# Values of the two shared heads in a tensor of their own, ordered by head, token in chunk and chunk

## The chip, the cores and the metric

One core of one Trainium2 chip runs the whole kernel. The metric is the device time of one execution in microseconds; lower is better. Engines are called as in the profile: PE (TensorE matmul), PEld (its weight loads), DVE (VectorE), ACT (ScalarE), POOL (GpSimd) and SP (SyncE), which here only issues DMA transfers.

## What is computed

One transformer layer over 4096 tokens of width 1024. Group A is chunked attention with eight heads of 64 over nine chunks of 64 tokens. Group B is sliding-window attention: eight query heads share two key/value heads, and each chunk of 64 queries sees its own chunk and the one before. The core of group B in the reference:

```python
qc = q.reshape(nb, nc, CHUNK, hkv, g, d)
kb = gather_band(k.reshape(nb, nc, CHUNK, hkv, d), B_LEFT_CHUNKS)      # 2 chunks = 128 tokens
vb = gather_band(v.reshape(nb, nc, CHUNK, hkv, d), B_LEFT_CHUNKS)
scores = jnp.einsum('bnqhgd,bnkhd->bnhgqk', qc, kb) * (d ** -0.5)
probs = jax.nn.softmax(jnp.concatenate([scores, sink], axis=-1), axis=-1)[..., :-1]
out = jnp.einsum('bnhgqk,bnkhd->bnqhgd', probs.astype(v.dtype), vb)
```

Both groups' outputs are gated, projected, added to the input, mixed with a gated embedding and normalised.

## The kernel before

Every float32 operand is split into a high and a low part, and each product is three matmuls. The work comes in four stages, one after the other, with all intermediates in tensors in HBM:

1. **Projection** (0 to about 1140 us of the profile). Four groups of 1024 tokens. The values come last in each group: for each of four m, 128 tokens wide, four units o. A unit is put together in one of two slots of `stage_out` by ACT (L1021) and DVE (L1359), and SP stores it (`store_value`, L558 to L564). One unit holds 128 tokens and five of the ten value heads, with the two shared heads of group B the last two of an odd o. ACT takes a slot of `stage_out` again once `unit_stored` has reached `stored_before(u)` (L171), which adds up 16 for each transfer that the earlier units of that slot issued.
2. **Stage A** (to about 1620 us). Eight heads, each in eight quads of 512 tokens. ACT copies a finished quad into one of four slots of `y_a` (L1085), and SP stores it in two transfers (L705). SP also loads the next head there, and, in the last head, what stage B starts with: `bq` for both query heads of a pair (L666), `bk` (L680) and `v_b` (`load_bv`, L683 to L695). `v_b` holds, for each of the two halves s of the sequence, 32 windows of 128 tokens in the partitions, 128 floats (high and low part of 64 values) for each.
3. **Stage B** (about 1620 to 1820 us). 64 steps; each pair of steps ("a double") gives two query heads of four chunks. PE runs scores, transposes and values with lags of up to seven steps; the four groups of 16 steps are (key/value head 0, half 0), (0, 1), (1, 0), (1, 1). The double's result is copied by DVE (L1586) into one of two slots of `y_b`, and SP stores it (L761). The copy of double d waits until the store of double d-2 has landed (`by_stored`), and PE's values of double d wait for the copy of d-2 (`by_copied`).
4. **Stage C** (to the end). Output projection, gate and normalisation, 32 tiles of 128 tokens.

All transfers that matter here are issued by SP, in the order of its program, on one queue (q1). The four calls of `load_bv`: half 0 of key/value head 0 in quad 3 of the last head of stage A; half 1 of head 0 at the very end of stage A, after SP has waited for all `y_a` stores (L748); half 0 of head 1 at step 24 of stage B, and half 1 of head 1 at step 40. The `bq` blocks of the next group of steps are issued at step 3, 4, 7, 8 and so on of each group, and `b_scores` of a block waits for both of its transfers. Neighbouring windows overlap by 64 tokens, so `load_bv` reads each token twice. Its source is walked as 128 tokens, then windows, then 128 floats:

```python
ap=[[row, P], [CHUNK * row, B_HALF // CHUNK - n0], [1, P]]     # row = 10 heads * 128 floats
```

Each contiguous piece is 512 bytes. One other transfer of the kernel is of interest: `bias_q_d` (L626), 1 MB from HBM to HBM, whose source and destination are both walked as 8 heads, then 128 rows, then 256 floats.

Of the kernel before, what the change touches and what calls it, by code (L numbers as in the profile page):

```python
# [5 lines left out]
D_MODEL, SEQ, CHUNK, HEAD = 1024, 4096, 64, 64  # L6
A_HEADS, A_LEFT, REL_CLIP = 8, 8, 128
B_HEADS, B_KV = 8, 2
# [7 lines left out]
P = 128  # L16
# [6 lines left out]
V_HEADS = A_HEADS + B_KV  # L23
VP = V_HEADS // 2
VW = VP * HEAD
# [3 lines left out]
PAIRS = (("qk", 0), ("qk", 256), ("qk", 512), ("bq", 2048), ("qk", 768), ("g", 1024), ("g", 1280), ("bq", 2304), ("g", 1536),  # L29
         ("g", 1792))  # L30
# [22 lines left out]
B_HALF = SEQ // 2  # L53
# [26 lines left out]
def unit(g, kind, a=0, b=0):  # L80
    return 58 * g + {"q": 4 * a + b, "v": 40 + 4 * a + b, "k": 56 + a}[kind]
# [49 lines left out]
def is_roped(a):  # L131
    return PAIRS[a][0] == "bq"
# [36 lines left out]


def stored_before(u):  # L171
    return sum(32 if v % 58 < 40 and PAIRS[v % 58 // 4][0] == "bq" else 16 for v in range(u % 2, u, 2))


def b_unit(u):
# [21 lines left out]
def build(nc, x_blocks, x, pT, pos, w_blocks, w_values, rel_rev, sinks, w_out, w_gate, w_ple, ln_g, ln_b, rope_const, out):  # L197
# [4 lines left out]
    with ctx:  # L202
        def sem(name):
            return ctx.enter_context(nc.semaphore(name))

        def scratch(name, shape):
            return nc.dram_tensor(name, shape, f32, kind="Internal").ap()
# [3 lines left out]

        bq_d = scratch("bq_d", [B_HEADS // 2, HEAD, SEQ // TB, 2, TB // CHUNK, 2, CHUNK])
        g_d = scratch("g_d", [D_A + D_B, SEQ])
        v_d = scratch("v_d", [SEQ, V_HEADS, 2, HEAD])
        ya_d = scratch("ya_d", [A_HEADS // 2, 2, 2, HEAD, SEQ])
        yb_d = scratch("yb_d", [D_B, SEQ])
        r_d = scratch("r_d", [(A_HEADS + B_HEADS) // 2, 2, SEQ])
# [20 lines left out]
        def sb(name, shape, dt=f32):  # L238
            return stage.enter_context(nc.sbuf_tensor(name, shape, dt))
# [23 lines left out]
        stage_out = sb("stage_out", [P, 2, 2, TB])  # L263
# [41 lines left out]
        bq = sb("bq", [P, 2, 2 * B_HALF], f32r)  # L305
# [33 lines left out]
        h = [sb(f"h{i}", [P, D_MODEL]) for i in range(3)]  # L339
# [34 lines left out]
        unit_stored = [sem(f"unit_stored{i}") for i in range(2)]  # L374
# [13 lines left out]
        bk_loaded, bv_loaded = ([sem(f"{n}_loaded{i}") for i in range(2)] for n in ("bk", "bv"))  # L388
# [108 lines left out]
        def _(sp):  # L497
# [60 lines left out]
            def store_value(g, m, o):  # L558
                u = unit(g, "v", m, o)
                tok = g * GT + (1 - o // 2) * TB + m * P  # L560
                sp.wait_ge(unit_done, u + 1)
                sp.dma_start(v_d[tok:tok + P, VP * (o % 2):VP * (o % 2) + VP, :, :].rearrange("t h c d -> t (h c d)"),
                             stage_out[:, u % 2, :, :].rearrange("p a b -> p (a b)")[:, 0:2 * VW]
                             ).then_inc(unit_stored[u % 2], 16)  # L564

            def store_key(g, j):
                u = unit(g, "k", j)
# [41 lines left out]
            for g in range(GROUPS):  # L609
# [23 lines left out]
                for m in range(4):  # L633
                    if g + 1 < GROUPS:
                        load_x_block(g + 1, ("X22", "X12", "X11", "X21")[m])
                    if m == 0 and g + 1 == GROUPS:
                        sp.wait_ge(v_split, KT * GROUPS)
                        sp.wait_ge(w_split, 72 * GROUPS)
                        sp.wait_ge(bias_stored, 16)
                        load_bias(0, 0, first_loaded[0])  # L640
                        for i in range(2):
                            u = unit(g, "q", BK - 1, 2 + i)
                            sp.wait_ge(unit_stored[u % 2], stored_before(u + 2))
                        for p in range(PARTS):
                            for piece in range(2):
                                load_job(0, 0, piece, first_loaded[p], p * PART, (p + 1) * PART)
                    for o in range(4):
                        store_value(g, m, o)
# [33 lines left out]

            def load_bv(kv, s):  # L683

                row = V_HEADS * P
                n0 = 1 if s == 0 else 0
                if s == 0:
                    sp.dma_start(v_b[HEAD:P, 0, 0, :].bitcast(f32),
                                 v_d[0:CHUNK, A_HEADS + kv, :, :].rearrange("t c d -> t (c d)")).then_inc(bv_loaded[s], 16)
                first = (s * B_HALF + n0 * CHUNK - CHUNK) * row + (A_HEADS + kv) * P  # L690
                sp.dma_start(v_b[:, s, n0:B_HALF // CHUNK, :].bitcast(f32),
                             bass.AP(tensor=v_d.tensor, offset=first,
                                     ap=[[row, P], [CHUNK * row, B_HALF // CHUNK - n0], [1, P]])
                             ).then_inc(bv_loaded[s], 16)

            def stage_a(it, load_next):
                for s in range(2):
# [3 lines left out]
                    for q in range(QUADS):  # L701
# [20 lines left out]
                        if not more:  # L722
                            if q < JB:
                                load_bq(0, q, 0)
                            if q in (1, 2):
                                load_bk(0, 0, (q - 1,))
                            if q == 3:
                                load_bv(0, 0)
                            if q == QUADS - 2:
                                sp.wait_ge(scores_used, A_HEADS * NT + 1)  # L730
                                for block in range(JB):
                                    load_bq(0, block, 1)


            for i in range(2):
                sp.wait_ge(unit_stored[i], stored_before(58 * GROUPS + i))
# [16 lines left out]

            load_bk(0, 1)
            load_bv(0, 1)

            def store_yb(d):
# [41 lines left out]
            for step in range(B_ALL + B_DRAIN):  # L799
# [10 lines left out]
                if group in (1, 2) and since == 8:  # L810
                    sp.wait_ge(bvalues_done, B_UNITS * group)
                    load_bv(1, group - 1)
# [138 lines left out]
        def _(act):  # L951
# [38 lines left out]
            def rope_hi(u, rope, row):  # L990
                act.wait_ge(rope_done, rope + 1)
                act.wait_ge(unit_stored[u % 2], stored_before(u))
                act.activation(stage_out[:, u % 2, 0, :].bitcast(f32r), row, ACT.Copy).then_inc(unit_act, 1)
# [1018 lines left out]
```

## Time and profile before

| | us |
|---|---|
| runs of the kernel before | 2667.42, 2664.97, 2667.95 (median 2667.42) |
| the profiled execution | 2672.35 |
| its span | 2670.5 |
| PE busy in the span | 2504.1 (94%) |
| DVE, ACT, POOL busy | 1710.8, 1181.6, 354.6 |
| mean granted TensorE clock | 0.971 of full speed |

The span is the time from the first to the last instruction of the profiled execution; 1.85 us of its 2672.35 us lie around it. Busy times of different engines overlap, so their sum says nothing; a gap on PE in a stage where PE is busy throughout is what moves the end.

### The profile page before, as it was taken

The numbers are of one execution on the slowest core, as the hardware profiler recorded it, in microseconds if no ns is written. First come the engines' busy times: TensorE is split into PE (matmuls) and PEld (weight loads), VectorE is DVE, ScalarE is ACT, GpSimd is POOL, SyncE is SP. The second block draws the span as 40 slices with busy tenths as digits, with TensorE's granted clock in tenths as the row PEclk, the third lists the DMA queues.
The fourth block names the chain that finished last, engine by engine and source line by source line (L and its number), as shares of the span: only waits on it lengthen the run. The fifth ranks groups of instructions, "written<-read, shape, count | busy, mean of one in ns | idle before, by whom it ended". The sixth has DMA issues, their size and how long they took to land. (4 is left out here: it accounts for less than half of the span.)

```text
span 2670.5 us, 38487 instructions
## 1 busy us (share of the span) xinstructions
PE 2504.1 (94%) x13620; PEld 2178.2 (82%) x13620; DVE 1710.8 (64%) x3215; ACT 1181.6 (44%) x2406; POOL 354.6 (13%) x192
## 2 busy tenths in 40 slices
PE   6989999999999999999999999876999999999997
PEld 4778887888789877889999998865888888888886
DVE  8777788778776888378878786774343433433333
ACT  4333433343333433178878787763222222322322
POOL 0100000000000000000000000011434344343441
PEclk8999999999999999989999998988999999999998
DMA  3655365435544554566656537876444444544540
GB/s 122 190 154 148 112 201 158 129 129 188 164 120 147 180 159 107 181 198 196 207 172 205 169 111 235 263 193 185 107 122 117 109 122 118 121 117 108 124 117 24
DMA packets 359331, 402.60 MB, mean 151 GB/s; under 512 B 83576, under 2 KB 265992, under 8 KB 353416
## 3 DMA queue, kind: packets, MB, share of 16 engines
q1 hardware_dynamic: 358280, 399.78, 50.5%
q8 instruction: 91, 1.49, 0.2%
q0 software_dynamic: 896, 0.80, 0.1%
q14 instruction: 64, 0.52, 0.1%
HBM read 265.50 MB, written 136.07 MB: 150 GB/s over the span
## 5 line engine op out<-in xcount | busy, mean ns | idle before, releaser
L1611 DVE TENSOR_TENSOR y_lo<-y_raw,y_hi 128x1024 fp32r<-128x1024 f32 x32 | 39.2, 1226 | 397.7 <-ACT y_hi L1123 397.7
L924 POOL TENSOR_TENSOR y_raw<-y_two 128x512 f32<-128x512 f32 x32 | 41.2, 1287 | 1732.7 <-DMA y_two<-ya_d 1732.7
L1514 DVE CUSTOM_DVE_ANT_0 prob<-psum,bias 128x640 f32<-128x640 f32 (+4 forms) x256 | 199.2, 778 | 88.1 <-issue 87.6
L965 ACT ACTIVATE wop_hi<-w_raw 128x512 fp32r<-128x512 f32 x288 | 173.4, 621 | 158.7 <-DVE w_raw L1255 141.9
L1094 ACT ACTIVATE prob<-prob,small 128x640 f32<-128x640 f32 (+4 forms) x256 | 203.9, 797 | 65.7 <-DVE small L1514 61.7
L1713 PE MATMUL psum<-xs_lo_b,wop_hi 128*128 128x512 f32 x528 | 206.5, 391 | 0.0
L1713 PE MATMUL psum<-wo_hi,y_hi 128*128 128x512 f32 x512 | 203.2, 397 | 1.4 <-DVE wo_lo L1606 1.4
L1530 DVE TENSOR_TENSOR pt_lo<-psum,pt_hi 128x640 fp32r<-128x640 f32 (+4 forms) x256 | 199.1, 778 | 6.2 <-ACT pt_hi L1103 6.2
L1713 PE MATMUL psum<-xt_hi,wop_hi 128*128 128x512 f32 x480 | 188.9, 394 | 14.6 <-DVE wop_lo L1260 7.5
L1260 DVE TENSOR_TENSOR wop_lo<-w_raw,wop_hi 128x512 fp32r<-128x512 f32 x288 | 195.5, 684 | 8.9 <-ACT wop_hi L965 8.7
L1713 PE MATMUL psum<-wo_lo,y_hi 128*128 128x512 f32 x512 | 200.1, 391 | 0.0
L1713 PE MATMUL psum<-wo_hi,y_lo 128*128 128x512 f32 x512 | 200.0, 391 | 0.0
L1713 PE MATMUL psum<-wg_hi,hT_hi 128*128 128x512 f32 x512 | 199.4, 389 | 0.0
L1713 PE MATMUL psum<-wg_lo,hT_hi 128*128 128x512 f32 x512 | 199.4, 389 | 0.0
L1713 PE MATMUL psum<-wg_hi,hT_lo 128*128 128x512 f32 x512 | 199.3, 389 | 0.0
L1713 PE MATMUL psum<-xt_lo,wop_hi 128*128 128x512 f32 x480 | 187.7, 391 | 0.0
L1713 PE MATMUL psum<-xt_hi,wop_lo 128*128 128x512 f32 x480 | 187.6, 391 | 0.0
L1713 PE MATMUL psum<-xs_hi_a,wop_hi 128*128 128x512 f32 x352 | 141.5, 402 | 44.3 <-DVE wop_lo L1260 30.4
L1788 PE MATMUL psum<-ident,prob 128*128 128x128 f32 x1200 | 182.7, 282 | 0.3 <-DVE pt_lo L1530 0.3
L1713 PE MATMUL psum<-pt_hi,av 128*128 128x256 f32 x720 | 173.1, 268 | 6.7 <-issue 6.4
L1103 ACT ACTIVATE pt_hi<-psum 128x640 fp32r<-128x640 f32 (+4 forms) x256 | 168.1, 657 | 13.5 <-PE psum L1788 10.0
L1713 PE MATMUL psum<-pt_lo,av 128*128 128x256 f32 x720 | 171.1, 284 | 0.0
(207 smaller groups left out, 6455.7 us busy)
## 6 DMA issues: line engine op xcount, KB each, us to landing
w_raw<-in_w_blocks SPq DMA_DIRECT2D x168, 256.0 KB, 3.9
qk_d<-stage_out SPq DMA_DIRECT2D x72, 512.0 KB, 3.7
v_d<-stage_out SPq DMA_DIRECT2D x64, 320.0 KB, 2.2
bq_d<-stage_out SPq DMA_DIRECT2D x64, 256.0 KB, 4.2
g_d<-stage_out SPq DMA_DIRECT2D x64, 256.0 KB, 2.2
ya_d<-y_a SPq DMA_DIRECT2D x128, 128.0 KB, 2.6
bq<-bq_d SPq DMA_DIRECT2D x32, 512.0 KB, 5.9
y_two<-ya_d SPq DMA_DIRECT2D x32, 512.0 KB, 4.7
```

What stands on the lines that cost most here:

```text
L924: pool.tensor_tensor(y_raw[:, s, 0:KT // 2, :], two[:, :, 0, :], two[:, :, 1, :], ALU.add).then_inc(y_joined, 1)
L965: act.activation(wop_hi[:, n % W_RING, :, :], w_raw[:, i, :, :], ACT.Copy).then_inc(w_hi_done, 1)
L1094: act.activation(prob[:, r, NBW - n * P:NBW], prob[:, r, NBW - n * P:NBW], ACT.Exp, bias=a_low(r), scale=-1.0, accum_out=a_sum[:, s, t:t + ...
L1103: act.activation(pt_hi[:, (t // 2) % PT_SLOTS, e + BAND - n:e + BAND, e * P:e * P + P], src.rearrange("p (j q) -> p j q", q=P), ACT.Copy). ...
L1260: dve.tensor_tensor(wop_lo[:, n % W_RING, :, :], w_raw[:, i, :, :], wop_hi[:, n % W_RING, :, :].bitcast(f32), ALU.subtract).then_inc(w_spl ...
L1514: dve.tensor_tensor_reduce(out=prob[:, r, NBW - n * P:NBW].rearrange("p (a b) -> p a b", a=2), in0=psum[:, 0:2, 0:n * P // 2], in1=bias[:, ...
L1530: dve.tensor_tensor(pt_lo[at], src.rearrange("p (j q) -> p j q", q=P), pt_hi[at].bitcast(f32), ALU.subtract).then_inc(probsT_split, 1)
L1611: dve.tensor_tensor(y_lo[:, :, :], y_raw[:, s, :, :], y_hi[:, :, :].bitcast(f32), ALU.subtract).then_inc(y_split, 1)
L1713: return pe.matmul(dst, lhs, rhs, start=start, stop=stop)
L1788: last = pe.transpose(psum[:, b, (j % 4) * P:(j % 4) * P + P], prob[:, t % RING, NBW - (n - j) * P:NBW - (n - j - 1) * P], ident[:, :])
```

## The change

The values of group A's eight heads stay in `v_d`, whose rows get shorter (eight heads in place of ten). The values of the two shared heads go to a new tensor `bv_d`, ordered by key/value head, token in its chunk (64), chunk (64) and the 128 floats. An odd value unit is stored in three transfers in place of one: three heads of group A for 128 tokens, and two of 64 tokens each for the two shared heads. `load_bv` reads from `bv_d`, so that one partition's windows are contiguous; its source is walked as 2 chunks of a window, then 64 tokens, then windows, then 128 floats. The destination is the same.

```diff
 def stored_before(u):
-    return sum(32 if v % 58 < 40 and PAIRS[v % 58 // 4][0] == "bq" else 16 for v in range(u % 2, u, 2))
+    def stores(v):
+        v %= 58
+        if v < 40:
+            return 2 if is_roped(v // 4) else 1
+        return 3 if v < 56 and v % 2 == 1 else 1
+
+    return sum(16 * stores(v) for v in range(u % 2, u, 2))
...
-        v_d = scratch("v_d", [SEQ, V_HEADS, 2, HEAD])
+        v_d = scratch("v_d", [SEQ, A_HEADS, 2, HEAD])
+        bv_d = scratch("bv_d", [B_KV, CHUNK, SEQ // CHUNK, P])
...
-                sp.dma_start(v_d[tok:tok + P, VP * (o % 2):VP * (o % 2) + VP, :, :].rearrange("t h c d -> t (h c d)"),
-                             stage_out[:, u % 2, :, :].rearrange("p a b -> p (a b)")[:, 0:2 * VW]
-                             ).then_inc(unit_stored[u % 2], 16)
+                row = stage_out[:, u % 2, :, :].rearrange("p a b -> p (a b)")
+                if o % 2 == 0:
+                    sp.dma_start(v_d[tok:tok + P, 0:VP, :, :].rearrange("t h c d -> t (h c d)"), row[:, 0:2 * VW]
+                                 ).then_inc(unit_stored[u % 2], 16)
+                    return
+                sp.dma_start(v_d[tok:tok + P, VP:A_HEADS, :, :].rearrange("t h c d -> t (h c d)"),
+                             row[:, 0:(A_HEADS - VP) * P]).then_inc(unit_stored[u % 2], 16)
+                for c in range(2):
+                    sp.dma_start(bv_d[:, :, tok // CHUNK + c, :].rearrange("v q d -> q v d"),
+                                 row[c * CHUNK:c * CHUNK + CHUNK, (A_HEADS - VP) * P:2 * VW]
+                                 .rearrange("q (v d) -> q v d", d=P)).then_inc(unit_stored[u % 2], 16)
...
-                row = V_HEADS * P
                 n0 = 1 if s == 0 else 0
                 if s == 0:
                     sp.dma_start(v_b[HEAD:P, 0, 0, :].bitcast(f32),
-                                 v_d[0:CHUNK, A_HEADS + kv, :, :].rearrange("t c d -> t (c d)")).then_inc(bv_loaded[s], 16)
-                first = (s * B_HALF + n0 * CHUNK - CHUNK) * row + (A_HEADS + kv) * P
+                                 bv_d[kv, :, 0, :]).then_inc(bv_loaded[s], 16)
+                width = SEQ // CHUNK * P
+                first = kv * CHUNK * width + (s * (B_HALF // CHUNK) + n0 - 1) * P
                 sp.dma_start(v_b[:, s, n0:B_HALF // CHUNK, :].bitcast(f32),
-                             bass.AP(tensor=v_d.tensor, offset=first,
-                                     ap=[[row, P], [CHUNK * row, B_HALF // CHUNK - n0], [1, P]])
+                             bass.AP(tensor=bv_d.tensor, offset=first,
+                                     ap=[[P, 2], [width, CHUNK], [P, B_HALF // CHUNK - n0], [1, P]])
                              ).then_inc(bv_loaded[s], 16)
```

## Rows read from the trace of the kernel before

**Rows 1.** Page, DMA issues (KB each, median us to landing) and queue (packets, MB, share)

```profile
v_d<-stage_out SPq DMA_DIRECT2D x64, 320.0 KB, 2.2
...
v_b<-v_d SPq DMA_DIRECT2D x2, 2048.0 KB, 14.2
...
q1 hardware_dynamic: 358280, 399.78, 50.5%
```

**Rows 2.** Busy time by stage, stage B: us, each engine (instructions), PEclk, DMA share, GB/s

```profile
1620.00:1815.00 195.00, 163.34 (x1172) 149.69 (x1172) 144.06 (x244) 136.78 (x596) 12.09 (x6) 0.85 0.78 229
```

**Rows 3.** Transfers with `v_b`, the four of line L691: us to landing

```profile
DMA to landing us min/median/max: 9.8/12.4/15.5
```

**Rows 4.** Timeline of SP, end of stage A: start us, us, what

```profile
1598.13 0.59 SPq L691 DMA_DIRECT2D v_b<-v_d  x1
1601.45 14.46 SPq L705 DMA_DIRECT2D ya_d<-y_a  x6
1615.96 2.54 SPq L666 DMA_DIRECT2D bq<-bq_d  x4
...
1627.84 0.60 SPq L691 DMA_DIRECT2D v_b<-v_d  x1
```

**Rows 5.** Timeline of PE, the first scores of stage B

```profile
1620.43 0.44 PE L1713 MATMUL psum<-bk_hi,bq 128*128 128x128 f32 x1 [3.36 <-DMA bq<-bq_d]
```

**Rows 6.** Timeline of SP around the two loads inside stage B

```profile
1677.76 1.43 SPq L666 DMA_DIRECT2D bq<-bq_d  x2
...
1679.88 0.59 SPq L691 DMA_DIRECT2D v_b<-v_d  x1
1681.83 6.84 SPq L761 DMA_DIRECT2D yb_d<-y_b  x2
...
1721.35 0.59 SPq L691 DMA_DIRECT2D v_b<-v_d  x1
```

**Rows 7.** Timeline of DVE, copies of doubles into `y_b`

```profile
1652.26 1.21 DVE L1586 COPY y_b<-psum 64x1024 f32<-64x1024 f32 x1
...
1680.60 1.21 DVE L1586 COPY y_b<-psum 64x1024 f32<-64x1024 f32 x1
...
1685.29 1.21 DVE L1586 COPY y_b<-psum 64x1024 f32<-64x1024 f32 x1
...
1692.61 1.22 DVE L1586 COPY y_b<-psum 64x1024 f32<-64x1024 f32 x1 [2.49 <-DMA yb_d<-y_b]
...
1698.17 1.21 DVE L1586 COPY y_b<-psum 64x1024 f32<-64x1024 f32 x1
...
1703.88 1.21 DVE L1586 COPY y_b<-psum 64x1024 f32<-64x1024 f32 x1
...
1727.41 1.20 DVE L1586 COPY y_b<-psum 64x1024 f32<-64x1024 f32 x1
...
1735.02 1.22 DVE L1586 COPY y_b<-psum 64x1024 f32<-64x1024 f32 x1 [2.77 <-DMA yb_d<-y_b]
```

**Rows 8.** Windows (columns as in rows 2), in a load of `aq_lo` with 16 KB rows

```profile
1216.00:1218.00 2.00, 2.00 (x19) 2.00 (x18) 1.75 (x5) 2.00 (x5) 0.00 (x0) 1.00 1.01 434
```

**Rows 9.** Windows, just after DVE's wait at 1692 us

```profile
1696.00:1698.00 2.00, 2.00 (x12) 2.00 (x12) 1.13 (x2) 1.88 (x9) 0.00 (x0) 0.50 0.25 50
```

**Rows 10.** Timeline of SP: the issue of `bias_q_d`

```profile
126.51 1.34 SPq L626 DMA_DIRECT2D bias_q_d<-bias_d  x1
```

**Rows 11.** Windows (columns as in rows 2), while `bias_q_d` is under way

```profile
130.00:131.00 1.00, 1.00 (x6) 0.83 (x5) 1.00 (x3) 0.66 (x2) 0.00 (x0) 1.00 0.49 161
```

**Rows 12.** Waits from 120 to 150 us: us in total, times, longest

```profile
DVE w_raw L1255 <- DMA w_raw<-in_w_blocks: 7.0, 1, 7.0
```

**Rows 13.** Waits over the whole span: ACT for the store of a value unit

```profile
ACT stage_out L1021 <- DMA v_d<-stage_out: 31.6, 9, 16.1
```

**Rows 14.** Timeline of SP: stores of value units in the first group

```profile
267.65 7.04 SPq L562 DMA_DIRECT2D v_d<-stage_out  x4
...
281.38 7.40 SPq L562 DMA_DIRECT2D v_d<-stage_out  x4
```

## Prediction

> **What bounds the kernel now.** I read the share of busy time first: PE is busy for 94% of the span, so a change in the loads can gain only where PE is kept waiting. Then the windows by stage: stage B is where that happens. In its 195 us PE is busy for 163.3 us, at a mean clock of 0.85, while the DMA engines are at 0.78 [rows 2]. Then the list of DMA issues, for what the change touches: 64 stores of value units that land in 2.2 us, and the four large loads of `v_b` [rows 1], which take 9.8 to 15.5 us from issue to landing [rows 3]. Last, the timelines of SP, PE and DVE around these loads, for what stands behind them.
>
> There the reader is to see that it is not the load's own reader that suffers. The load of 1679.88 is followed on the same queue by the store of a finished double, issued at 1681.83 [rows 6]; the copy of the double after next needs that store landed. It should have come at 1685.29 + 4.7 = 1690.0 (copies come 4.7 us apart when nothing holds them, 1680.60 to 1685.29), and came at 1692.61, after a wait of 2.49 us for the store [rows 7]. The load of 1721.35 does the same, with a wait of 2.77 us [rows 6, 7]. After the first of them the clock is at 0.50, that is 1.2 GHz of 2.4 [rows 9], and the next two copies come 5.6 and 5.7 us apart in place of 4.7, 1.9 us more [rows 7]. So whatever sits on the queue ahead of those stores is on the path.
>
> **The change, part by part.**
>
> *The shape of the loads.* Bytes and destination stay the same; the contiguous piece grows from 512 bytes to 31 or 32 windows, 15,872 or 16,384 bytes. But the outermost count of the source goes from 128 to 2 (the two chunks of a window). If a transfer is dealt out to the DMA engines along the outermost count, two of the 16 carry all of it. Does the trace know such a case? `bias_q_d` has an outermost count of 8 and 1 MB. It is issued at 126.51 with other transfers queued behind it [rows 10], yet from 130 to 131 us the mean share of the engines is 0.49, about eight of 16 [rows 11], and a weight load behind it is so late that DVE waits 7.0 us for it [rows 12]. One window is no proof, but it is the nearest row there is to a small outermost count, and it points to a deal along it. Even a transfer over eight engines held up what stood behind.
>
> The Trainium skill states such a rule outright: "DMA: Bandwidth & Descriptors", section "Why a DMA increments its semaphore by 16 and not by 1", has the number of engines as the largest number up to 16 that divides the slowest count of both sides, which for 2 and 128 gives 2. By that rule the sum is the one below; by 16 engines it would be the gain of the first rival.
>
> *The time of one load on two engines.* With 16 KB rows the engines moved 434 GB/s at a share of 1.01, so 27.1 GB/s each [rows 8]. Two engines then take 1,015,808 / 27.1 = 37.5 us each for a half-0 load and 38.7 us for a half-1 load. The slow bound is the mean of the queue, 399.78 MB in 50.5% of 16 engines over 2670.5 us [rows 1], 18.5 GB/s each: 55 to 57 us. I take 27.1, since its rows have the same length. With 16 engines the load would take 2.1 MB / 434 = 4.8 us, the other end. All transfers behind it on the queue use all 16 engines, so they are done only when the two slow ones get to them.
>
> *Load 1 (1598.13, last head of stage A).* It starts at about 1599.5 and ends at 1637. The stores of `y_a` behind it hurt nobody: eight quads over four slots, and the slots of quads 4 to 7 wait for stores ahead of the load. But the second half of `bq` for the first group is issued at 1615.96 [rows 4], and the first scores of stage B wait for it already today, until 1620.43 [rows 5]. It lands at about 1641: **20.6 us**.
>
> *Load 2 (1627.84 now, [rows 4]).* SP issues it after all `y_a` stores have landed and after two loads of `bk`, so at about 1646, 5 us after the new start of stage B (1641). Two `bk` loads (2 x 1.08 MB at 434 GB/s, 5 us) and latency lie ahead, so the two engines begin at 1653 and end at 1692; the store of the first double lands at 1693. The third copy needs it. Today it comes at 1652.26 [rows 7], 31.8 us after the first scores, so it would come at 1673: a wait of **20 us**. `bq` for step 16, issued behind the same load, is let go at the same moment and is needed later, so it adds nothing.
>
> *Loads 3 and 4 (1679.88 and 1721.35).* Two `bq` transfers are ahead [rows 6]: start at 1682, end at 1719.5, the store lands at 1721.5, the copy was due at 1690.0: 31.5 us, less the 2.5 of today, **29 us**. Load 4 starts at 1723.5, ends at 1762, the store lands at 1764, the copy was due at 1727.41 + 4.7 = 1732.1: 32 less 2.8, **29 us**. `v_b` itself is in time, or let go together with the store: it is needed 14 steps of 2.35 us, 33 us, after the issue, and the wait has pushed that back.
>
> *The clock.* Each long wait of PE is followed by a stretch at 1.2 GHz, worth 1.9 us by the two slow gaps of [rows 7]. The third load pays it today; waits 2 and 4 add **4 us** together, the first is at the start of stage B.
>
> *The stores.* 32 odd value units issue three transfers for one: 64 more issues of about 0.6 us on SP, each unit's last one 1.2 us later. PE is in its value products there, and ACT waits for such a store 9 times for 31.6 us in all, 16.1 of them in one wait, so it is a slot that is sometimes short already [rows 13]. If all 32 delays came through it would be 38 us. But the four units of one m reach SP within 7.04 us, and the next m's only at 281.38, a pause of 6.7 us that takes up a delay of 1 or 2 us [rows 14]; near the zero end then: **2 us**, for the last group, where the loads of the first head crowd the queue. The new pieces of 512 bytes are few. `av` reads the same bytes as before from shorter rows: 0 us, covered by the six quads between its load and its use; were it some us later, the four slots of `y_a` give the stores behind it as much room.
>
> Sum: 20.6 + 20 + 29 + 29 + 4 + 2 = 105 us, against the profiled execution's 2672.35: 2777. That execution is 4.9 us above the median of the runs, so I give 2667.4 + 105 = **2772 us**, 3.9% slower.
>
> **The rivals.**
>
> *Sixteen engines carry it: faster.* The outermost count of 128 on the destination side may decide alone. Place: loads 3 and 4. Each would be through in 4.8 us plus latency, half of today's 12 to 13, and the two waits go, 2.5 and 2.8 us, with 1.9 us of slow clock and perhaps 1 more; less 2 us for the stores. 2667.4 - 6 = 2661. For it speak the 512-byte pieces of today, whose loads need 12.4 us for what 434 GB/s does in 4.8 [rows 3, 8]; against it rows 11. It decides from eight engines on: with long pieces eight take 2.1 / (8 x 27.1), 9.7 us, and with some 2 us of latency that is today's 12 [rows 3]; below eight every load holds the stores up longer than today.
>
> *Sixteen engines, and nothing comes of it.* The pieces get longer but the wait for the store stays, since the `bq` blocks ahead of it fill the engines anyway, or the stores take back what the loads give: 2667, no change. The change then does not do what it says, since already today one transfer fills the 128 partitions.
>
> *Two engines, but only the readers of `v_b` wait.* If stores and loads behind it passed it, each load would have to be late by itself: 1 by some 3 us, 2 not at all (ready at 1673, and needed at step 22, 52 us after the first scores of 1620.43), 3 and 4 by 6 us each, less the two waits that go: 2667.4 + 9 = 2676. Against it: the stores of doubles behind today's loads land late [rows 7].
>
> **How the numbers follow.** Two engines with the queue held up: 0.80. Sixteen engines and faster 0.09, no change 0.05, only readers wait 0.06. A measurement of this kernel can tell about 0.2% (5 us) from no change, so faster 0.09, same 0.05, slower 0.86. Within the first case 6 us more for each load (23.5 GB/s) give 2796, and 18.5 GB/s, 18 us more for each, give 2843, so the high end is 2845. The low end takes the two waits around the start of stage B as half absorbed (20 us) and 6 us less for each of the others, then some rest for the clock: 2772 - 20 - 12 - 5 = 2735. As the shares of the cases add to 0.80 there, the range is 2735 to 2845.
>
> **What would show it.** Right: the four loads land in 38 to 50 us from issue; the DMA share falls to about 2/16, 0.12, for 25 us in four places; DVE's waits for the store of a double grow from 2.5 and 2.8 us to about 30, and a third of some 20 us comes at the first doubles; PE's wait for `bq` at the start of stage B grows from 3.4 to about 24; stage C and the projection stay as long as they are. Wrong: a load of `v_b` that lands in 7 us with a share near 1, or loads at 40 us with copies still 4.7 us apart; or ACT's waits for `v_d` and `bv_d` stores in the projection that grow by tens of us.

## The result and the profile after

The changed kernel takes 2792.82 us (median of four runs) against 2666.9 us for the kernel before: a ratio of 1.0475, with an interval of 1.0457 to 1.0493. The two profiled executions are 2792.72 and 2672.35 us, 120.4 us apart; their spans are 120.3 us apart, and the sums below are made between these two. One execution of run 2 below took 4624.35 us at a mean granted clock of 0.843 and does not enter its ratio.

PE is busy for about the same time as before, 2501.2 us against 2504.1, and waits longer. Busy times on the page of the changed kernel:

```profile
PE 2501.2 (90%) x13620; PEld 2174.9 (78%) x13620; DVE 1711.1 (61%) x3215; ACT 1180.3 (42%) x2406; POOL 354.7 (13%) x192
```

Its list of DMA issues (KB each; a median time to landing would stand behind it):

```profile
v_b<-bv_d SPq DMA_DIRECT2D x2, 2048.0 KB
v_b<-bv_d SPq DMA_DIRECT2D x2, 1984.0 KB
```

The DMA view of the stretch from 1765 to 1775 us, inside stage B (for the queue: packets, MB, share of 16 engines):

```profile
DMA packets 34, 0.54 MB, mean 54 GB/s; under 512 B 0, under 2 KB 0, under 8 KB 0
...
q1 hardware_dynamic: 34, 0.54, 12.7%
```

In those 10 us nothing moves but a load of `v_b`: 34 packets of 16 KB at a mean share of 12.7%. Two engines of 16 would be 12.5%, and 54 GB/s for two is 27 GB/s for each, what [rows 8] showed for one engine with long rows. The profile has no time to landing for these loads, so their end is read from who waits. By the rule of the Trainium skill ("DMA: Bandwidth & Descriptors", section "Why a DMA increments its semaphore by 16 and not by 1"), outermost counts of 2 and 128 give two engines. The trace agrees, with 12.7%.

The timeline of SP from the end of stage A on:

```profile
1595.37 0.56 SPq L706 DMA_DIRECT2D v_b<-bv_d  x1
1599.22 14.47 SPq L720 DMA_DIRECT2D ya_d<-y_a  x6
1613.74 15.81 SPq L681 DMA_DIRECT2D bq<-bq_d  x4
...
1649.66 0.54 SPq L706 DMA_DIRECT2D v_b<-bv_d  x1
1652.54 16.00 SPq L681 DMA_DIRECT2D bq<-bq_d  x4
1668.58 6.66 SPq L776 DMA_DIRECT2D yb_d<-y_b  x2
1675.29 22.35 SPq L681 DMA_DIRECT2D bq<-bq_d  x2
...
1734.78 0.53 SPq L706 DMA_DIRECT2D v_b<-bv_d  x1
...
1806.69 0.52 SPq L706 DMA_DIRECT2D v_b<-bv_d  x1
```

The timeline of PE, the first scores of stage B:

```profile
1643.59 0.45 PE L1728 MATMUL psum<-bk_hi,bq 128*128 128x128 f32 x1 [28.76 <-DMA bq<-bq_d]
```

The timeline of DVE, copies of doubles into `y_b`:

```profile
1663.30 1.21 DVE L1601 COPY y_b<-psum 64x1024 f32<-64x1024 f32 x1
...
1705.39 1.22 DVE L1601 COPY y_b<-psum 64x1024 f32<-64x1024 f32 x1 [32.57 <-DMA yb_d<-y_b]
...
1735.49 1.21 DVE L1601 COPY y_b<-psum 64x1024 f32<-64x1024 f32 x1
...
1778.89 1.22 DVE L1601 COPY y_b<-psum 64x1024 f32<-64x1024 f32 x1 [33.87 <-DMA yb_d<-y_b]
...
1789.23 1.21 DVE L1601 COPY y_b<-psum 64x1024 f32<-64x1024 f32 x1
...
1855.09 1.22 DVE L1601 COPY y_b<-psum 64x1024 f32<-64x1024 f32 x1 [37.49 <-DMA yb_d<-y_b]
```

Setting the same instructions of before beside them [rows 5, 7] gives where the 120.3 us come in:

| | before | after | later by | new in this step |
|---|---|---|---|---|
| first scores of stage B (load 1) | 1620.43 | 1643.59 | 23.2 | 23.2 |
| third copy (load 2) | 1652.26 | 1705.39 | 53.1 | 30.0 |
| ninth copy | 1680.60 | 1735.49 | 54.9 | 1.8 |
| copy behind load 3 | 1692.61 | 1778.89 | 86.3 | 31.4 |
| two copies later | 1703.88 | 1789.23 | 85.4 | -0.9 |
| copy behind load 4 | 1735.02 | 1855.09 | 120.1 | 34.7 |
| end of the span | 2670.5 | 2790.8 | 120.3 | 0.2 |

Almost nothing comes in before the end of stage A or after load 4. Three lines of SP show what the prediction had not priced: an issue is itself held up while the two engines are behind. Four `bq` transfers take 15.81 and 16.00 us to issue, and two take 22.35, where the four of 1615.96 took 2.54 [rows 4]. So the store of the first double, copied at 1663.30, is issued at 1668.58 only, behind the first four of stage B.

The windows around the end of load 2 (columns as in rows 2):

```profile
1693.00:1697.00 4.00, 0.00 (x0) 0.00 (x0) 0.00 (x0) 0.00 (x0) 0.00 (x0) 0.50 0.12 53
1697.00:1701.00 4.00, 0.00 (x0) 0.00 (x0) 0.00 (x0) 0.00 (x0) 0.00 (x0) 0.50 0.80 259
```

From 1681 to 1697 the share is 0.12 to 0.13, the load alone; then the other transfers come through, and the third copy follows at 1705.39.

### The profile page after: what moved, and what is told of

Read it like the earlier page. It is cut to its first block and busy times, and to the rows that moved or that the text cites. A ratio compares the mean times of both kernels' runs of the same rounds, so it can differ in the third digit from the quotient of the medians.

```text
span 2790.8 us, 38551 instructions
## 1 busy us (share of the span) xinstructions
PE 2501.2 (90%) x13620; PEld 2174.9 (78%) x13620; DVE 1711.1 (61%) x3215; ACT 1180.3 (42%) x2406; POOL 354.7 (13%) x192
## 5 line engine op out<-in xcount | busy, mean ns | idle before, releaser
L1728 PE MATMUL psum<-xt_hi,wop_hi 128*128 128x512 f32 x480 | 188.6, 393 | 12.4 <-DVE snap L1323 5.4
```

The source lines that it names most:

```text
L1728: return pe.matmul(dst, lhs, rhs, start=start, stop=stop)
```

## The experiments

Times are medians of the runs named; waits and rows are those of the profiled execution. Runs 3, 5 and 7 to 10 are one execution each. Executions of the kernel before on one chip lie up to 19 us apart, so a difference of less than about 10 us in those six says little by itself, and what is read from them are the waits. The kernel before took 2668.01 us on the chip of the first four (29 runs), 2671.75 on that of the next three, 2672.54 and 2665.58 on those of the last ones (one run each). The diffs show the main lines; the counts that PE waits for follow the number of transfers.

**1. All 16 engines, two halves.** Stores and tensor as in the change; the load:

```diff
-                sp.dma_start(v_b[:, s, n0:B_HALF // CHUNK, :].bitcast(f32),
-                             bass.AP(tensor=bv_d.tensor, offset=first,
-                                     ap=[[P, 2], [width, CHUNK], [P, B_HALF // CHUNK - n0], [1, P]])
-                             ).then_inc(bv_loaded[s], 16)
+                for hf in range(2):
+                    sp.dma_start(v_b[hf * CHUNK:hf * CHUNK + CHUNK, s, n0:B_HALF // CHUNK, :].bitcast(f32),
+                                 bass.AP(tensor=bv_d.tensor, offset=first + hf * P,
+                                         ap=[[width, CHUNK], [P, B_HALF // CHUNK - n0], [1, P]])
+                                 ).then_inc(bv_loaded[s], 16)
```

> The changed kernel with its tensor and its stores, but each large load of v_b split into two transfers of 64 partitions, whose source has the 64 tokens outermost. Theory (two DMA engines carry a load because its outermost count is 2): outermost counts are 64 now, all 16 engines work, a load lands in about 5 to 8 us, the four waits of 29, 33, 34 and 37 us go, and with the waits of 2.5 and 2.8 us of the kernel before gone too the time is about 2661, at most 2667. Rival (the new order in HBM is slow to read, or the stores cost): the loads stay slow and the time stays over 2750.

Measured: 2676.81 us (12 runs), 1.0028 of the kernel before, 1.0012 to 1.0044. So 116 of the 126 us go with the walk of the loads; bytes, order in HBM and stores are those of the change. But it is 0.28% slower than before, not faster: the waits behind loads 3 and 4 are 5.6 and 6.4 us, where the kernel before has 2.5 and 2.8, and a wait of 2.2 us stands behind load 2. Windows in load 3 (columns as in rows 2):

```profile
1690.00:1692.00 2.00, 1.63 (x14) 1.33 (x13) 1.36 (x4) 2.00 (x11) 0.00 (x0) 1.00 1.03 230
1692.00:1694.00 2.00, 2.00 (x20) 2.00 (x20) 0.88 (x2) 1.35 (x7) 0.00 (x0) 1.00 1.10 222
```

The engines are all busy and move half of the 434 GB/s of [rows 8]. Either a destination of 64 partitions does that, or the order in HBM; run 7 tells which.

**2. The stores alone.** The kernel before, with an odd value unit stored in three transfers into the same `v_d`:

```diff
-                sp.dma_start(v_d[tok:tok + P, VP * (o % 2):VP * (o % 2) + VP, :, :].rearrange("t h c d -> t (h c d)"),
...
+                for c in range(2):
+                    sp.dma_start(v_d[tok + c * CHUNK:tok + c * CHUNK + CHUNK, A_HEADS:V_HEADS, :, :]
+                                 .rearrange("t h c d -> t h (c d)"),
...
```

> The kernel before, its tensor and its loads, but every odd value unit is stored in three transfers as in the change. Theory (the delay is taken up by the pauses between the units of one m): 2667 to 2669. Rival (each of the 32 delays of about 1.2 us comes through): up to 2705.

Measured: 2669.55 us (12 runs, eleven of them in the ratio), 1.0006, 0.9992 to 1.0019: no difference that can be measured. ACT's waits for these stores grow from the 31.6 us of [rows 13] to 53.7, and the end does not move.

**3. One slow load.** Run 1, with load 3 alone walked as in the change:

```diff
+                if (kv, s) == (1, 0):
+                    half = many // 2
+                    for a, n in ((0, half), (half, many - half)):
+                        sp.dma_start(v_b[:, s, n0 + a:n0 + a + n, :].bitcast(f32),
+                                     bass.AP(tensor=bv_d.tensor, offset=first + a * P,
+                                             ap=[[P, 2], [width, CHUNK], [P, n], [1, P]])
+                                     ).then_inc(bv_loaded[s], 16)
+                    return
```

> As e1, but the third load (key/value head 1, half 0) is walked as in the change, 2 chunks outermost, in two transfers of 15 and 16 windows. Theory (every such load by itself holds up the queue): one wait of 31 to 35 us for the store of a double, about 33 us over e1, 2694 if e1 is at 2661. Rival (only the loads at the start of stage B matter, the later waits being their echo): within 5 us of e1.

Measured: 2705.03 us, 28 over run 1. One wait of 34.4 us, in place of run 1's 5.6, in the timeline of DVE:

```profile
1683.44 1.21 DVE L1611 COPY y_b<-psum 64x1024 f32<-64x1024 f32 x1
...
1722.65 1.22 DVE L1611 COPY y_b<-psum 64x1024 f32<-64x1024 f32 x1 [34.37 <-DMA yb_d<-y_b]
```

So each such load has its own price, and loads 1 and 2 are not needed for it.

**4. 16 engines, 128 partitions, long pieces.** The values of the shared heads are stored twice, once for each half of a window, and a load is one transfer with 128 rows outermost:

```diff
-        bv_d = scratch("bv_d", [B_KV, CHUNK, SEQ // CHUNK, P])
+        bv_d = scratch("bv_d", [B_KV, 2, CHUNK, SEQ // CHUNK, P])
...
+                sp.dma_start(v_b[:, s, n0:B_HALF // CHUNK, :].bitcast(f32),
+                             bv_d[kv, :, :, w0:w1, :].rearrange("h q n d -> (h q) n d")).then_inc(bv_loaded[s], 16)
```

> The values of the shared heads stored twice, once for each half of a window, so that a load of v_b is one transfer over 128 partitions with 16 KB each and 128 rows outermost; an odd value unit takes five transfers. Theory: all 16 engines, a load lands in 7 to 8 us, no waits for the store of a double in stage B, as e1 within 3 us; the stores cost 0 to 5 us more. Rival (one transfer over 128 partitions is what makes the load slow): over 2750.

Measured: 2670.1 us (12 runs), 1.0007, 0.9994 to 1.0019: level with the kernel before. One transfer over 128 partitions is not what is slow. The long pieces do read faster, 390 GB/s in a window in the middle of load 3 (columns as in rows 2),

```profile
1694.00:1696.00 2.00, 1.73 (x14) 1.27 (x13) 1.36 (x4) 2.00 (x11) 0.00 (x0) 1.00 1.07 390
```

and the waits shrink from 2.5 and 2.8 us to 1.3 and 2.3, but they do not go, as I had expected they would: the four large loads land in 9.3 to 13.1 us, median 11.7, not in 7 to 8, and the kernel before has 12.4 [rows 3]. So with 16 engines and 128 partitions the long pieces save some 1.6 us of waits, and nothing that the times show; the stores of this run are more than the change has, five transfers for three.

**5. Half the dose.** The change, but only the first half of each load's windows is walked with 2 outermost; the rest as in run 1:

```diff
+                half = many // 2
+                sp.dma_start(v_b[:, s, n0:n0 + half, :].bitcast(f32),
...
+                                     ap=[[P, 2], [width, CHUNK], [P, half], [1, P]])
...
```

> The changed kernel, but only the first half of the windows of each load is walked 2 chunks outermost; the others go as in e1, in two transfers of 64 partitions. Theory (a wait is the bytes on two engines at 27 GB/s each): half the bytes take 19 us less for each load; the two transfers of 64 partitions cost some 3 to 4 us of it: four waits of 14 to 24 us, the time at 2727 to 2745. Rival (a fixed price of such a transfer, whatever its size): four waits above 28 us, over 2780.

Measured: 2735.67 us, waits of 14.4 (`bq`), 21.2, 19.5 and 22.6 us. Half of the bytes, about half of the loss: 64 us over the kernel before of its chip, against 126. The price goes with the bytes and is not a fixed one for each transfer.

**6. Loads 3 and 4 in pieces, on the kernel before.** Layout and stores as before; each of the two loads in four transfers of 8 windows, issued as the windows come free:

```diff
-                if group in (1, 2) and since == 8:
-                    sp.wait_ge(bvalues_done, B_UNITS * group)
-                    load_bv(1, group - 1)
+                for g2 in (1, 2):
+                    for j, at in enumerate((-6, -2, 6, 10)):
+                        if step == GROUP * g2 + at:
+                            sp.wait_ge(bvalues_done, B_UNITS * (g2 - 1) + 2 * (j + 1))
+                            load_bv(1, g2 - 1, 8 * j, 8 * j + 8)
```

> The kernel before, with loads 3 and 4 cut into four pieces of 8 windows each, each issued as soon as the windows are free, at four steps over 16 steps of stage B. Theory (the waits of 2.5 and 2.8 us come from 2 MB ahead of one store in the queue): both waits go, and with them the stretch at 1.2 GHz behind the first; 5 to 8 us faster than the kernel before, 2660. Rival (these waits come from the bq blocks and strips, or what is gained is given back at the end of stage B): 2665 to 2669.

Measured: 2659.61 us (7 runs), 0.9961 of the kernel before, 0.9945 to 0.9977. This is the fastest version of the study, and with 12.1 us it gains more than the 5 to 8 expected. From the first scores to the last copy of stage B it takes 184.1 us, where the kernel before took 192.6; where the other 4 us come from is open, and they are within the spread of single executions. Both waits are gone, and the copies come 4.7 us apart there, in the timeline of DVE:

```profile
1685.05 1.21 DVE L1588 COPY y_b<-psum 64x1024 f32<-64x1024 f32 x1
...
1689.74 1.21 DVE L1588 COPY y_b<-psum 64x1024 f32<-64x1024 f32 x1
...
1694.50 1.21 DVE L1588 COPY y_b<-psum 64x1024 f32<-64x1024 f32 x1
```

**7. The kernel before with destinations of 64 partitions.** Its 512-byte pieces, each large load in two transfers:

```diff
+                for hf in range(2):
+                    sp.dma_start(v_b[hf * CHUNK:hf * CHUNK + CHUNK, s, n0:B_HALF // CHUNK, :].bitcast(f32),
+                                 bass.AP(tensor=v_d.tensor, offset=first + hf * CHUNK * row,
+                                         ap=[[row, CHUNK], [CHUNK * row, B_HALF // CHUNK - n0], [1, P]])
...
```

> The kernel before with its 512-byte pieces, each large load of v_b split into two transfers of 64 partitions. Theory (in e1 the destination of 64 partitions halves the rate, 222 to 230 GB/s there at a full share, not the order in HBM): the same rate of about 220 GB/s here, waits of 5 to 7 us behind loads 3 and 4 where the kernel before has 2.5 and 2.8, 7 to 12 us slower than it. Rival (long pieces with rows 32 KB apart are slow to read): waits as in the kernel before, within 3 us of it.

Measured: 2680.52 us, 8.8 over the kernel before of its chip, waits of 1.8, 6.3 and 7.5 us, and in load 3 these windows (columns as in rows 2):

```profile
1684.00:1686.00 2.00, 2.00 (x19) 1.81 (x17) 2.00 (x5) 1.19 (x6) 0.00 (x0) 1.00 1.22 176
1686.00:1688.00 2.00, 1.61 (x14) 1.37 (x14) 1.35 (x3) 2.00 (x12) 0.00 (x0) 1.00 1.23 197
```

So it is the split into two transfers of 64 partitions and not the order in HBM: with short pieces and the old order the waits are those of run 1, 6.3 and 7.5 us against 5.6 and 6.4, and the rate is below 200 GB/s, where the kernel before has about 300.

**8. The slow loads on another queue.** The change, with loads 3 and 4 issued by POOL:

```diff
+            for s in range(2):
+                pool.wait_ge(bscores_done, 16 * s + 24)
+                pool.wait_ge(bvalues_done, B_UNITS * (s + 1))
+                load_bv_pool(1, s)
```

> The changed kernel, its loads still walked 2 chunks outermost, but loads 3 and 4 (key/value head 1) are issued by POOL, on its own queue and with semaphores of their own, and no longer by SP. Theory (the stores of doubles wait because they stand behind the load in SP's queue): the waits of 33.9 and 37.5 us shrink below 10 us each, what is left being the load's own reader and shared engines, and the time falls from 2793 to 2725 to 2755. Rival (the two engines are taken, whatever the queue): the waits stay above 30 us and the time at 2785 or more.

Measured: 2789.89 us. The rival's number, though not its single waits, and my theory falls as far as it said that the place in SP's queue is the cause. Behind load 4 there are two waits, 15.7 and 20.3 us, in place of one of 37.5, and behind load 3 three in place of one of 33.9, 65.3 us in sum against 71.4, here in the timeline of DVE:

```profile
1760.44 1.22 DVE L1616 COPY y_b<-psum 64x1024 f32<-64x1024 f32 x1 [12.67 <-DMA yb_d<-y_b]
...
1771.11 1.22 DVE L1616 COPY y_b<-psum 64x1024 f32<-64x1024 f32 x1 [5.03 <-DMA yb_d<-y_b]
...
1788.44 1.22 DVE L1616 COPY y_b<-psum 64x1024 f32<-64x1024 f32 x1 [11.62 <-DMA yb_d<-y_b]
```

The loads themselves, whose time to landing is shown here, take 51.9 and 54.4 us, where 37.5 and 38.7 would do at 27.1 GB/s. I read it so, without a row that names the engines: two engines change between the queues, everybody's share becomes slower, and the sum nearly stays.

**9. The slow loads in pieces.** The change, loads 3 and 4 cut and issued as in run 6, on SP.

> The changed kernel, loads 3 and 4 still walked 2 chunks outermost, but cut into four pieces of 8 windows, issued at the four steps of the run of the loads in pieces. A piece keeps two engines for 9.7 us. Theory (a store waits only for the bytes that stand ahead of it just then, and the two slots of y_b take up some 8 us of it): the two waits of 33.9 and 37.5 us become up to eight of 3 to 5 us, the time falls to 2735 to 2755. Rival (the sum of bytes on the two engines counts, however it is spread): 2785 or more.

Measured: 2786.55 us. Again the rival's number. After load 2's wait there are seven in the stretch of loads 3 and 4 (5.3, 6.6, 4.7, 13.9, 6.6, 4.8 and 8.3 us, 50 in sum), each followed by a slow gap. The two slots of `y_b` do not take up 8 us for each piece. My reading, which no run tests by itself, is that the pair of engines has no such spare time.

**10. In pieces, on POOL's queue.** Runs 8 and 9 together:

```diff
+                for j, at in enumerate((-6, -2, 6, 10)):
+                    pool.wait_ge(bscores_done, 16 * (s + 1) + at)
+                    pool.wait_ge(bvalues_done, B_UNITS * s + 2 * (j + 1))
+                    load_bv_pool(1, s, 8 * j, 8 * j + 8)
```

> As the run with POOL's queue, but loads 3 and 4 also cut into four pieces of 8 windows (512 KB each, 2 chunks outermost), issued by POOL at the four steps. The Trainium skill (DMA: Bandwidth & Descriptors, section Why a DMA increments its semaphore by 16 and not by 1) says that transfers issued by GpSimd on few engines take their engines from a round-robin cursor, those of SP always the lowest ones. New theory after the last two runs (what counts is the time for which one pair of engines is taken, together with everything else that needs that pair, in whatever queue): if the pairs change from piece to piece, the waits behind loads 3 and 4, about 65 us in sum there and 50 us and slow clock in the run with pieces on SP, fall below 30 us in sum, and the time is 2730 to 2760. If the pairs do not change, or if the sum of bytes of such transfers counts on its own: 2780 to 2790, as in both those runs.

Measured: 2760.01 us, at the upper edge of the new theory's range. Behind the eight pieces the waits are 0.9, 0.5, 1.2, 0.7, 2.9 and 2.5 us, 8.7 in sum, where run 9 has 50 and run 8 has 65. Two of them in the timeline of DVE:

```profile
1775.83 1.22 DVE L1617 COPY y_b<-psum 64x1024 f32<-64x1024 f32 x1 [1.24 <-DMA yb_d<-y_b]
...
1793.78 1.22 DVE L1617 COPY y_b<-psum 64x1024 f32<-64x1024 f32 x1 [2.87 <-DMA yb_d<-y_b]
```

These are not all the waits. The last piece is issued at 1834.76 and lands 15.1 us later, and PE waits for `v_b` itself, which it does in none of the other runs. From the view of the tile `v_b`, who waited for it (us, times):

```profile
  PE psum L1744: 15.5, 1
```

And load 2's wait grew from about 30 to 43.7 us, since the first piece is issued beside that load: it landed after 34.2 us, and from 1690 to 1700 us the packets of SP's queue took 8.5% of the engines' time and those of POOL's 3.8%, together the 12.3% of one pair. So the bytes of loads 3 and 4 cost 8.7 + 15.5 us and some 13 beside load 2, 37 us in sum: more than the 30 that the new theory allowed, but well below 50 and 65. The time is 94.4 us over the kernel before of its chip, where runs 8 and 9 are 117.4 and 114.0 over.

Queue and cutting together save some 20 us, and either by itself saves little. A pair that changes from piece to piece would explain that. The Trainium skill ("DMA: Bandwidth & Descriptors", section "Why a DMA increments its semaphore by 16 and not by 1") says so of GpSimd's transfers on few engines. Which engines carried a later piece is not seen in any row here, so the rotation is argued, the outcome measured.

## Why the prediction was right, and where not

The forecast was 2772 us, within 2735 to 2845; measured 2792.82, slower as said, with the first case's mechanism: two engines for each of the four loads, and the stores of doubles late behind them. Step by step:

- **Two engines.** Right. 12.7% of the engines' time and 54 GB/s in the trace of the change; run 1 takes 116 of the 126 us back by walking the same bytes with 64 rows outermost. The sign that I took for the nearest row, the transfer `bias_q_d`, pointed the right way.
- **27.1 GB/s for an engine.** Right: 54 GB/s for two. The slow bound of 18.5 was not needed.
- **Load 1**, 20.6 us: measured 23.2 at the first scores, and 25.4 from the end of stage A, whose last copy to `y_a` comes 2.2 us earlier than before. **Load 3**, 29: measured 31.4; in run 3 it costs 28 over run 1, which has a wait of 5.6 us there already.
- **Load 2**, 20: measured 30.0. This is the term that was mis-sized most. I let the store of the first double stand right behind the load. SP, held up in the issue of four `bq` transfers for 16.0 us, issued it 5.3 us after its copy, behind them. The load was through at about 1697, 2 to 3 us later than forecast, counted from the start of stage B. The third copy came 8 us behind that, where the forecast gave the store 1 us. Four `bq` transfers of 512 KB take about 5 of these 8 us, by an estimate from 434 GB/s [rows 8]; the rest is not placed.
- **Load 4**, 29: measured 34.7. The copy is let go 48.4 us after the load's issue, where 38.7 us of transfer, two `bq` ahead and a landing make about 43. The first strips of stage C's weights are issued behind it; which of the some 5 us is theirs stays open.
- **The clock**, 4: 1.8 in the gaps after load 2, nothing new after load 3 (-0.9), 0.2 after load 4, about 1. **The stores**, 2: run 2 finds none, 1.0006 (0.9992 to 1.0019).
- **The mechanism behind the load.** Half right. "All transfers behind it on the queue use all 16 engines, so they are done only when the two slow ones get to them" is what happens, but it is not the place in the queue that sets the price. Run 8 takes the loads out of that queue and run 9 cuts them up in it, and they save 3 and 6 us (9 and 12 against the kernel before of their chip). An estimate of the work on each engine fits that better. In the kernel before the engines are at 0.78 in stage B's 195 us [rows 2], 152 us for each. Take off three loads at 4.8 us and put on three at 38: each of the two engines then has about 252 us of work in a stretch of 195, 57 us too much (50, if today's loads are taken off at the 7 us that 300 GB/s gives). As long as the same pair carries all three and nothing moves out of the stage, no order can hide those; 97 came out (120.3 less 23.2), and the count does not say where the other 40 are. Run 10, where the loss falls by some 20 us, does not keep to that condition if the pair rotates.
- **The signs.** Waits of 32.6, 33.9, 37.5 and 28.8 us came where they were named, and stage C and the projection kept their length. A share of 0.12 for 25 us in four places did not: the longest stretches are 16 us in load 2 and 12 in load 3 (1766 to 1778), and the other two have it only for a few us at a time, since other transfers come between. And one sign of being wrong came: ACT's waits for `v_d` and `bv_d` stores grew from 31.6 us to 35.3 + 20.8. Run 2 shows that such a growth costs nothing here, so it was not the sign that it was taken for.
- **The rivals.** *Sixteen engines, faster*: run 4 shows what it would have been, level with before, so its 6 us were too many as well, and the second rival's number is the one that came. *Only readers of `v_b` wait*: refuted by the waits of 32.6, 33.9 and 37.5 us for the store of a double.

The time of the median is 21 us above the forecast: 15.3 us by the terms above (120.3 against 105), and the rest since the profiled execution of before was 5 us above its median and that of after was not.

## What to carry to other kernels

Look at the outermost count of both sides of a transfer before anything else: longer pieces in HBM are no gain if the walk that gives them starts with a count of 2. If it must, cut the transfer so that each part has many rows outermost, and keep 128 partitions in each; or store the data twice. Price a slow transfer first by the work that it puts on its engines against the time that they have left, and only then by its place in a queue. And if a large load stands ahead of a short store that somebody waits for, cut it into pieces as its buffer comes free: that gave 0.39% here (0.23% to 0.55%) with no new layout.

## What I had not expected of the hardware

- A load whose destination is 64 partitions moved 222 to 230 GB/s with long pieces and 169 to 197 with pieces of 512 bytes, at a mean share of 1.0 to 1.3, where 128 partitions gave 365 to 390 and about 300. The engines look as busy and move about 60%.
- SP's issue of a transfer took up to 16 us for four, and 22.35 us for two, while two of the 16 engines were behind. SP can be held up in an issue as in a wait.
- Putting the slow loads on a queue of their own did not free the others: the loads took 51.9 and 54.4 us, where about 38 is the estimate for two engines at 27.1 GB/s each, and the sum of the waits fell by 6 us only.
